# Building the second expert table: a share of the scaled one-hots on GpSimd, and fewer half-vector adds on VectorE meanwhile

**Profile.** How to read it: one execution, slowest core, us unless ns; L and a number is a source line. 1 busy time by engine, 2 the same in 40 slices (tenths; PEclk the granted TensorE clock), 3 DMA queues, 4 the chain that set the end, 5 groups by cost and what they waited for, 6 DMA issues and landing times.

```text
span 2719.9 us, 22289 instructions
## 1 busy us (share of the span) xinstructions
PE 2224.0 (82%) x7260; PEld 1231.2 (45%) x7260; DVE 1816.2 (67%) x2612; ACT 613.1 (23%) x1427; POOL 1234.9 (45%) x858
## 2 busy tenths in 40 slices
PE   8999999999999998988999967762330049999996
PEld 3544444444545443433444467662330045555553
DVE  2222101787787866655675999899999996666666
ACT  1222001122222121001001122223999361000000
POOL 2000000145454445434453386666788875454444
PEclk9999999999899999999999988886555579999998
DMA  9998998899999999999999999999999999999998
GB/s 359 345 355 287 302 319 308 315 397 407 387 409 401 405 381 413 406 366 412 399 412 362 413 396 421 421 421 404 422 421 421 422 348 363 409 401 409 410 408 347
DMA packets 271476, 1047.28 MB, mean 385 GB/s; under 512 B 19856, under 2 KB 19856, under 8 KB 203280
## 3 DMA queue, kind: packets, MB, share of 16 engines
q0 software_dynamic: 113792, 697.85, 63.1%
q1 hardware_dynamic: 154880, 343.97, 34.5%
q10 hardware_dynamic: 2704, 4.21, 0.4%
HBM read 1036.50 MB, written 9.45 MB: 385 GB/s over the span
## 4 chain that ended last, share of the span: by engine, by line
PE 39%; DMA 34%; DVE 11%; POOL 9%; issue 6%; ACT 1%; SPq 0%; POOLq 0%; DVEq 0%; ACTq 0%
PE ps L630 35%; DMA yTr<-in_peer_v,fold 10%; DMA bigs<-in_peer_u,fold 7%; POOL bigr L601 6%; DMA bigr<-in_peer_v,fold 5%; DMA bigr<-in_w_br_a 3%; DVE hr L1781 3%; DVE bigr L1758 3%; DMA bigs<-in_peer_v,idxnow 3%; DMA bigr<-in_w_in 2%; PE ps L947 2%; DMA bigs<-in_peer_u,idxnow 1%; POOL spare L601 1%; DMA bigr<-in_w_out 1%; POOL bigs L601 1%
## 5 line engine op out<-in xcount | busy, mean ns | idle before, releaser
L630 PE MATMUL ps<-bigr 128*128 128x512 f32 x1920 | 848.2, 599 | 31.3 <-DMA bigr<-in_w_in 11.7
L630 PEld LDWEIGHTS ps<-bigr 128*128 128x128 f32 x1920 | 363.7, 192 | 474.7 <-issue 434.6
L550 POOL DMA_INDIRECT bigs<-in_peer_u,idxnow x128 | 237.9, 1859 | 518.5 <-DVE bigs L1696 501.0
L630 PE MATMUL ps<-bigr,bigs 128*128 128x512 f32 x896 | 399.9, 600 | 14.6 <-DMA bigr<-in_w_in 12.9
L1781 DVE SCALAR_TENSOR_TENSOR hr<-yTr,fold,hr 128x1024 f32<-128x1024 f32 x205 | 263.3, 1284 | 128.9 <-DMA yTr<-in_peer_v,fold 127.2
L1696 DVE SCALAR_TENSOR_TENSOR bigs<-bigs 128x2048 f32<-128x2048 f32 x128 | 292.9, 2290 | 78.1 <-DMA bigs<-in_peer_u,idxnow 77.1
L1686 DVE SCALAR_TENSOR_TENSOR bigs<-bigs,acts 128x2048 f32<-128x2048 f32 x128 | 300.9, 2350 | 57.1 <-DMA bigs<-in_peer_v,idxnow 56.9
L611 POOL DMA_INDIRECT yTr<-in_peer_v,fold x205 | 212.2, 1035 | 197.6 <-DVE hr L1781 186.4
L1758 DVE SCALAR_TENSOR_TENSOR bigr<-bigr 128x2048 f32<-128x2048 f32 x122 | 277.9, 2290 | 15.3 <-DMA bigr<-in_peer_u,fold 13.9
L630 PEld LDWEIGHTS ps<-bigr,bigs 128*128 128x128 f32 x896 | 167.5, 192 | 214.2 <-issue 197.5
L601 POOL DMA_INDIRECT bigr<-in_peer_u,fold x122 | 239.6, 1964 | 49.4 <-issue 36.1
(11 more groups left out here) (286 smaller groups left out, 2453.6 us busy)
## 6 DMA issues: line engine op xcount, KB each, us to landing
bigr<-in_w_in SPq DMA_DIRECT2D x160, 1024.0 KB, 9.4
spare<-in_peer_v SPq DMA_DIRECT2D x96, 512.0 KB, 6.8
bigr<-in_w_out SPq DMA_DIRECT2D x32, 1024.0 KB, 7.0
bigr<-in_w_pq SPq DMA_DIRECT2D x32, 1024.0 KB, 7.8
bigr<-in_w_br_a SPq DMA_DIRECT2D x16, 1024.0 KB, 9.6
bigr<-in_w_br_b SPq DMA_DIRECT2D x16, 1024.0 KB, 10.5
bigr<-in_peer_v SPq DMA_DIRECT2D x32, 512.0 KB, 6.8
bigr<-in_ckT_a POOLq DMA_DIRECT2D x2, 2048.0 KB, 9.3
```

Of the source, the lines that this page charges most:

```text
L550: pool.indirect_dma_start(row, None, table[:, :], bass.IndirectOffsetOnAxis(ap=col, axis=0)).then_inc(loaded, 16)
L630: last = mm(ps[:, bank + t, :], src[:, k0 + k, t * P:(t + 1) * P], wring[:, s, k, :], start=(k0 + k == 0), stop=(k0 + k == kt - 1))
```

**Timings so far.**

- time, median of 3 runs: 2726.99 us (2721.11 to 2730.19)
- the profiled execution: 2721.92 us, its span 2719.9 us
- PE (TensorE matmul): 2224.0 us busy, 82% of the span
- DVE (VectorE): 1816.2 us, 67%
- ACT (ScalarE): 613.1 us, 23%
- POOL (GpSimd): 1234.9 us, 45%
- second table, first to last matmul group: 2199.9 to 2254.8 us
- dense matmuls: 2255.4 to 2695 us
- half vectors, first to last add: 2197.6 to 2711.9 us

**Reference program.**

```python
def experts(args):
    xb, ib, gb = args
    a = jnp.einsum("thkd,td->thk", peer_u[ib], xb)
    act = jax.nn.gelu(a, approximate=False) * gb
    return jnp.einsum("thk,thkd->td", act, peer_v[ib])
```

**Change tried.** In the second table, the scaled column one-hots of groups 3, 7, 11, ..., 31 are made by GpSimd with four `tensor_scalar` instructions (equal, then times the activation) into a buffer of their own; ScalarE makes those of the other 24. GpSimd does this between its gathers of half vectors, at fixed places in their order. VectorE adds a half vector in two groups of three (22 in all) where it added one in each (32), and the 10 others come after the groups.

```diff
@@ -359,6 +360,20 @@
 
             return ER.u_base[ring(k)] + 16 * sum(ring(m) == ring(k) for m in range(k + 1))
 
+        hot_p = pwork[:, 2 * CW:3 * CW].rearrange("p (q n) -> p q n", q=QUAD)
+
+        def by_pool(t, q):
+
+            return t == 1 and q % EACH == DIAG
+
+        def made_by_act(t, q):
+
+            return QUADS * t + sum(not by_pool(t, m) for m in range(q + 1))
+
+        def scaled_hot(t, q):
+
+            return hot_p if by_pool(t, q) else hot_a[t][:, (made_by_act(t, q) - 1) % 2, :, :]
+
         def i_slot(t, q):
 
             return early_i[q % ROWS if t and q < 2 * ROWS else q % 2]
@@ -430,7 +445,7 @@
                 elif i == 2:
                     sp.wait_ge(ER.u_free, last_dot(1) + 1)
                 elif i == 3:
-                    sp.wait_ge(ER.a_hot, QUADS + 2 * QUAD)
+                    sp.wait_ge(ER.a_hot, made_by_act(1, 2 * QUAD - 1))
                 elif i >= VD:
                     sp.wait_ge(ER.d_done, i - VD + 1)
                 sp.dma_start(ER.dense[b], a["peer_v"][i * P:(i + 1) * P, 0:DC]).then_inc(ER.d_loaded[b], 16)
@@ -602,8 +617,26 @@
                                         bass.IndirectOffsetOnAxis(ap=eidx[t][:, s:s + 1], axis=0)
                                         ).then_inc(ER.u_loaded[u], 16)
             halves = a["peer_v"].rearrange("n (h d) -> (n h) d", h=2)
+
+            def scaled(m):
+
+                q = m * EACH + DIAG
+                if m == 0:
+                    pool.wait_ge(ER.act_placed, 2)
+                    pool.wait_ge(ER.pair_placed, 2)
+                else:
+                    pool.wait_ge(ER.g_done, QUADS + q - EACH + 1)
+                for n in range(QUAD):
+                    at = q * QUAD + n
+                    last = pool.tensor_scalar(hot_p[:, n, :], iotaP, pairT[1][:, 1, at:at + 1],
+                                              ractT[:, 1, at:at + 1], ALU.is_equal, ALU.mult)
+                last.then_inc(ER.p_hot, 1)
+
+            scaled_at = {VBUF + 8 * m // 3: m for m in range(QUADS // EACH)}
             for k in range(2 * SLOTS):
                 t, s = divmod(k, SLOTS)
+                if k in scaled_at:
+                    scaled(scaled_at[k])
                 if k >= VBUF:
                     pool.wait_ge(ER.v_free, k - VBUF + 1)
                 elif k == VBUF - 1:
@@ -915,11 +948,14 @@
                     g = QUADS * t + q
                     b = g % 2
                     pe.wait_ge(ER.i_hot, g + 1)
-                    pe.wait_ge(ER.a_hot, g + 1)
+                    if by_pool(t, q):
+                        pe.wait_ge(ER.p_hot, q // EACH + 1)
+                    else:
+                        pe.wait_ge(ER.a_hot, made_by_act(t, q))
                     if g >= 2:
                         pe.wait_ge(ER.g_placed, g - 1)
                     for n in range(QUAD):
-                        last = mm(ps[:, 4 + b, n * P:(n + 1) * P], hot_a[t][:, b, n, :], i_slot(t, q)[:, n, :],
+                        last = mm(ps[:, 4 + b, n * P:(n + 1) * P], scaled_hot(t, q)[:, n, :], i_slot(t, q)[:, n, :],
                                   start=(n == 0), stop=True, **sk)
                     last.then_inc(ER.g_done, 1)
 
@@ -1236,11 +1272,11 @@
 
                 g = QUADS * t + q
                 act.wait_ge(ER.j_hot, g + 1)
-                if t:
-                    act.wait_ge(ER.g_done, g - 1)
+                if t and q >= 2:
+                    act.wait_ge(ER.g_done, g - (1 if by_pool(t, q - 1) or by_pool(t, q - 2) else 0) - 1)
                 hot = early_j[q] if t else hot_j[:, g % 2, :, :]
                 for n in range(QUAD):
-                    last = act.activation(hot_a[t][:, g % 2, n, :], hot[:, n, :], ACT.Copy,
+                    last = act.activation(scaled_hot(t, q)[:, n, :], hot[:, n, :], ACT.Copy,
                                           scale=ractT[:, t, q * QUAD + n:q * QUAD + n + 1])
                 last.then_inc(ER.a_hot, 1)
 
@@ -1335,7 +1371,7 @@
             prompt_gelu(1)
             scaled(1, 0)
             for q in range(QUADS):
-                if q + 1 < QUADS:
+                if q + 1 < QUADS and not by_pool(1, q + 1):
                     scaled(1, q + 1)
                 place_table(1, q)
 
@@ -1803,10 +1839,11 @@
             for q in range(QUADS):
                 if q >= 2 * ROWS + 2:
                     hots(q)
-                add_half(q)
+                if q % 3 < 2:
+                    add_half(2 * (q // 3) + q % 3)
                 if 2 <= q < ROWS + 4:
                     hots(q + ROWS - 2)
-            for k in range(QUADS, 2 * SLOTS):
+            for k in range(sum(q % 3 < 2 for q in range(QUADS)), 2 * SLOTS):
                 add_half(k)
             dve.wait_ge(ER.d_done, P)
             for t in range(2):
```

More of the change, by code:

```diff
@@ L192, in __init__ @@
         self.a_hot = sem("a_hot")
+        self.p_hot = sem("p_hot")
         self.g_done = sem("g_done")
```

**Forecast.** The prediction took VectorE and ScalarE to bound the second table, and half vectors, with DMA saturated in the dense stretch, to end the kernel. The table gives back 7.5 us, the tail grows by 16: 8 us later, 2735 us, range 2721 to 2746.

**After the run.** Run time went up by 1.2%.

| | before | after |
|---|---|---|
| time, median | 2725.33 us, 4 runs (2721.11 to 2730.19) | 2756.84 us, 4 runs (2755.41 to 2757.61) |
| span of the profiled execution | 2719.9 us | 2754.2 us |
| second table, first matmul to first dense matmul | 55.5 us | 69.9 us |
| dense matmuls | 439.7 us | 441.4 us |
| tail, last dense matmul to last half-vector add | 16.7 us | 30.2 us |

The kernel is slower: the ratio of after to before is 1.0117, 95% interval 1.0104 to 1.0130. The table has grown by 14.4 us, the dense stretch by 1.7 and the tail by 13.5, 29.6 us in all. The other 4.7 us between the two spans lie ahead of the table, which starts at 2204.7 us instead of 2199.9.

A forecast was written before the change was run, and what follows sets the result against it.

The forecast's parts named there:

- the forecast's tail: Behind the dense matmuls: about 21 adds left instead of 11, at 1.6 us each, so the tail grows by 16 us.
- its term for the table: Second table: ScalarE falls to about 45 us, VectorE to about 44; the stage takes 49 to 50 us, 7 to 8 less.
- the price of GpSimd's one-hots: Second table: 32 added GpSimd instructions at 0.55 us each, 2.2 us for every four groups, beside gathers filling 37 of 57 us.
- I expect it to be ready in time: Second table: GpSimd's buffer of one-hots is wanted some three groups later, so it should be ready by then.
- the half vectors keep their pace in the dense stretch: Dense stretch: DMA is saturated at 409 GB/s and a half vector comes every 2.0 us, which an earlier start doesn't quicken.
- The way to "faster": Dense stretch: with hidden DMA room, half vectors every 1.93 us instead of 2.05, twelve more in, 2719 us; faster: 0.12.
- an earlier start of the matmuls changes nothing: Dense matmuls start and end 7 to 8 us earlier, but half vectors end the kernel and come no quicker for it.

**Why the prediction was wrong.**

The prediction was 2735 us, with a range of 2721 to 2746, and "slower" a little likelier than "the same". The measured time is 2756.84 us, 31.5 us above before. The kernel is slower as forecast, but by four times as much, and outside the range. The direction came out right because of the forecast's tail alone; its term for the table had the wrong sign.

**The main cause is in two halves of like size.** GpSimd, which was given a quarter of the second table's scaled one-hots, became the bottleneck of the second table, which grew from 55.5 to 69.9 us; and ten half-vector adds moved out of the table, behind a dense stretch that cannot take them in, which made the tail behind the matmuls grow from 16.7 to 30.2 us.

**Wrong: the price of GpSimd's one-hots.** The step that failed was the term of 0.55 us for each of 32 new GpSimd instructions, 2.2 us for every four groups, and with it "I expect it to be ready in time", that nobody would wait for GpSimd. The 0.55 us came from a multiply by a constant on a tile of the same size, made while VectorE was idle, in the first microseconds of the kernel. The new instruction, with two operations and two per-partition operands, takes 0.78 us alone and 1.39 us in the mean beside VectorE's work, which is 5.5 us for every four groups instead of 2.2. With its gathers GpSimd then needs 8.7 us for every four groups (69.9 us for eight rounds), where the prediction's own numbers give 5.3 (2.2, and 3.1 for gathers: two thirds of 37 us in eight rounds), which it did not add up; it was busy for 63.6 of the 69.9 us, and in the table it never waited for another engine for more than 1.3 us. With the VectorE adds (and the gathers) taken out of the table the same 32 instructions fell to 0.96 us in the mean. Two stretches of the changed kernel tell VectorE from the gathers: with VectorE idle and DMA at 415 GB/s one took 0.78 us; with VectorE busy and no DMA at all one took 1.90. Of the 44.2 us that they took in the changed kernel, 25 (32 x 0.78) are their own, and some 19 are waits for VectorE. Without those 19 us, the table would have been near 51 us: that is an estimate, and no run shows it.

The profile of before showed such an instruction at one moment and in one company only. What should have made the range wider: VectorE was busy for 54 of 57 us in just the stretch to which the new GpSimd work was moved.

**Wrong in its consequence: 7 to 8 us given back by the table.** The forecast was 49 to 50 us for the table once ScalarE and VectorE had less to do, and they were in fact relieved about as computed (44 and 43 us busy, against 45 and 44). But with GpSimd's part left out, and ScalarE making all one-hots, the table took 53.5 us, 2 less than before: ScalarE was then busy for 51.7 of them. So nearly all of the planned gain hung on GpSimd.

**Right: the tail.** The prediction had the ten adds that were put off still missing when the matmuls end, 16 us at 1.6 us each. (Its own source, "ten in 17 us", is 1.7 each; 1.67 was measured.) With the new order of the adds alone the tail grew by 16.6 us, from 16.7 to 33.3, with 20 adds in it instead of 10, and the kernel took 2738.76 us, 14.6 above before. The dense stretch ran at 410 GB/s there and took the usual 212 adds (213 before). In the whole change it grew by 13.5 us only: the dense matmuls took 1.7 us longer, the first of them partly at the lower clock, 215 adds went in, and 18 were left.

**Right as far as it was tested: the half vectors keep their pace in the dense stretch.** The way to "faster", twelve more of them at 1.93 us each, didn't open: in the changed kernel it was 215 in 441.4 us, 2.05 each, at 409 GB/s. That an earlier start of the matmuls changes nothing was hardly tested, since they started later; where they started 2 us sooner after the table began (the adds' order alone), 212 went in.

**The two halves together.** The sum as it was made, -7.5 + 16 = +8, should have read +14 + 14, and 2 for the dense matmuls; the 2 us that are left of the 31.5 are within the spread of the kernel before (2721 to 2730 us). Neither half would have been good alone: the adds' order alone cost 14.6 us, GpSimd's one-hots alone, with an add in every group, 36.7 us and a table of 94.2 us. There GpSimd had 32 gathers to issue, and its one-hots took 1.71 us each, with VectorE at work for 84% of their time (74% in the whole change). With half of GpSimd's share (every eighth group) the table took 55.9 us and the kernel 2740.68 us, which is still no better than leaving GpSimd out.

**What to carry to other kernels.**

Before work goes to an engine that looks half idle, add up its queue over one period of the stretch in question: here 3.2 us for gathers with the pauses around them and 5.5 us for one-hots, against the 7 us that four groups took before. Price the instruction beside the engines that will run with it, not from a row where it ran alone; and expect all that stands behind it in the same queue, here the gathers, to come late. Work that is put off from a stretch with free DMA time to behind a stretch that is full comes back at the end: here ten adds, 16.6 us.

**What the runs showed of the hardware.**

A GpSimd `tensor_scalar` on 128x128 float32, equal and then times, with an operand for each partition in both steps, took 0.78 to 0.81 us with VectorE idle. When it came up while VectorE was in an instruction with two inputs in SBUF, it took the rest of that instruction and 0.66 us more (0.63 + 0.66 = 1.29 us, in the run with no adds in the table), and up to 2.60 us where VectorE had the next such instructions ready: that one began at 2223.67 us in the changed kernel, beside an add and two row one-hots.

```profile
2222.94 1.62 DVE L1817 SCALAR_TENSOR_TENSOR hr<-yTr,fold,hr 128x1024 f32<-128x1024 f32 x1 [3.01 <-DMA yTr<-in_peer_v,fold]
2223.67 2.60 POOL L631 TENSOR_SCALAR pwork<-fold 128x128 f32<-128x128 f32 x1
2224.48 1.28 DVE L1805 TENSOR_TENSOR normed<-fold 128x512 f32<-128x512 f32 x2
```

These are the timeline's lines of that moment. It works the other way too: this add started 0.05 us after a GpSimd one-hot (2222.89 to 2223.68) and took 1.62 us where the usual one takes 1.28, while the one-hot kept its 0.79. The Trainium skill, "SBUF — State Buffer", section "Who interferes with whom", says that a VectorE instruction with two SBUF inputs contends with a GpSimd instruction that reads SBUF, and section "SBUF: two separate sides" that whichever starts first keeps the shared ports for its whole instruction while the other stands still. The 1.29 and the 0.79 us agree with that. For the one of 2.60 us it says nothing on who is served next. In the other direction the measurement differs from it: the add above lost 0.34 us only, though the one-hot ran on for 0.74 us beside it, and an add at 2234.69 us, which began 0.29 us after a GpSimd one-hot of 0.79 us (2234.40 to 2235.19), took its usual 1.28 us and lost nothing.

TensorE's granted clock was 0.84 in the mean of the changed table, with idle stretches of up to 3.9 us between its groups, against 0.95 before, where they lasted up to 1.7 us; where GpSimd alone bound the table, at 94.2 us, it was 0.72. The levels are 1.2 and 2.4 GHz (0.50 and 1.00), so it was at the lower one for part of the table. GpSimd set the table's length and waited only once for TensorE, for 1.3 us, so that can have cost little there; but the dense matmuls began partly at the lower level: the clock was 0.89 in their first 15.4 us, and they took 441.4 us instead of 439.7.

```profile
2274.60:2290.00 15.40, 15.40 (x32) 8.32 (x33) 7.58 (x6) 0.00 (x0) 10.96 (x9) 0.89 0.91 324
```

That is the changed kernel's first part of the dense stretch, in the columns used above: TensorE is busy throughout, and the clock is still below 1.00.
